# The last expert's token rows combined on ScalarE and VectorE, an earlier turn of the gathered rows, B, C and x among the first transfers, and B without its zero halves

## The chip, the cores and the metric

The kernel runs on one core of a Trainium2 chip. The metric is the device time of one launch in microseconds, the median of the runs shown below. All data are float32. The engines are TensorE (PE, with its weight loads PEld), VectorE (DVE), ScalarE (ACT), GpSimd (POOL) and SyncE (SP), and each runs its own list of instructions in order. They wait for each other on semaphores.

## The reference

Two layers on 256 tokens of 1024 channels. Each layer normalises, modulates, projects, runs a state-space head group beside a windowed attention, projects out and adds. Layer 0 then has a dense SwiGLU and layer 1 a top-2-of-8 expert SwiGLU. A last norm closes.

```python
for l in range(DEPTH):
    sh_m, sc_m, g_m, sh_f, sc_f, g_f = jnp.split(c_act @ w_ada[l] + b_ada[l], 6, axis=-1)
    proj = modulate(rms_norm(x, norm_mix_g[l]), sh_m, sc_m) @ w_in[l]
    y_ssm = s5_mixer(u_ssm, ..., b_re[l], b_im[l], c_re[l], c_im[l], ...)   # complex diagonal scan
    y_attn = swa_sink_attention(q, k, v, attn_sinks[l])
    x = x + g_m * (concat(rms_norm(y_ssm), rms_norm(y_attn)) @ w_out[l])
    h = modulate(rms_norm(x, norm_ffn_g[l]), sh_f, sc_f)
    f = dense_swiglu(h, ...) if l == 0 else moe_swiglu(h, w_router, w_gate, w_up, w_down)  # top 2 of 8
    x = x + g_f * f
return rms_norm(x, final_norm_g)
```

## The kernel before

**Weights.** SP loads all weights through `ring`, seven slots of 1 MB, in the order of a list `stream`. The first eight loads are the four modulation products `mod_quarters(0, 0)` to `(0, 3)` of layer 0 (two slots each). A slot is loaded again when its last reader has signalled.

**The start.** ACT and DVE work out small tables of the state space (`state_scalars`). POOL loads B (`b_raw`, which carries zeros in one half of its columns) and C, writes zeros to `products`, and loads the gate biases. DVE makes the powers of B in `b_chain` (four blocks of 1024 elements a partition in `b_pow`), then normalises x (`norm(0)`). PE runs three of the modulation products, turns half of `b_pow` with `w1_round(0)` (ACT copies it to `W1`), runs the fourth, joins all four (`mod_join`), and turns the normalised rows (`turn`). DVE and ACT modulate into `hT`. PE then turns the other half of `b_pow` (`w1_round(1)`), and projects (`project_u(0)`, `project_u(1)`). The powers of C (`c_chain` on DVE, `spread_c` on POOL) follow, and are wanted by `tp_round`.

**Between the layers.** In `norm(2)` ACT copies the fourth quarter of `W1` (`w1_copy_half(3)`) between the two tiles' squares, behind its wait for the second half of x. PE waits for that copy before it turns the first tile.

**The experts.** Eight jobs follow, one for each expert (and more if an expert has over 128 rows, which these inputs don't need: `more` is 0). A job is 42 steps k, each of one ring slot, and a step is two units of 1024 columns. For each unit ACT rounds the weights to `w_hi`, DVE subtracts (`w_lo`, line 1305), and PE runs six matmuls of 512 columns on `w_hi` and `w_lo`. There are four buffers (`SPLITS`), so ACT can write unit u once PE has left unit u-4. Steps 0 to 27 are gate and up, 28 to 41 down. After every fourth step PE turns a piece of `e_act` (line 1810, four transposes). At k = 34 PE turns the next job's token rows (`gather_rows`, line 1740, eight transposes). DVE modulates them at k = 37 (`gathered_mod`, eight instructions on `hg`) and makes `hg_lo` at k = 39, and ACT `hg_hi` at k = 38.

**The rows' way back.** At k = 1 ACT copies the product of the job before to `y_sb`, and POOL stores it in `products`. When the first seven experts' products are there, in job 7, POOL gathers each token's two rows into `acc` and `xn` (four indirect transfers) and combines them in `own_rows` with ten instructions of 128x1024: acc = acc g1, xn = xn g2, acc = acc + xn, acc = acc gate, xs = xs + acc, for each of two tiles. The last expert's product comes back through `scatter`, four matmuls at the end.

All eight jobs are in a loop on PE (ACT and DVE write job 0 out and loop over 1 to 7). Behind it stands an `If` whose first body is a loop over more jobs, and whose `Else` goes on to the end.

Of the kernel before, what the change touches and what calls it, by code (L numbers as in the profile page):

```python
# [19 lines left out]
P = 128  # L20
# [51 lines left out]
def build(nc, x, small, prm, b_in, c_raw, cst, w_ada, b_ada, w_in, w_glu, w_out, w_gate, w_up, w_down,  # L72
          moe_gate, moe_up, moe_down, final_g, out):
    with ExitStack() as ctx:
# [66 lines left out]
        b_raw = [place(f"b_raw{l}", [P, 2, 512], offset=(r_blk + 28672, r_tab + 16384)[l]) for l in range(DEPTH)]  # L141
        b_tmp = [place(f"b_tmp{l}", [P, 2, 512], offset=(r_blk + 24576, r_xn + 4096)[l]) for l in range(DEPTH)]
# [4 lines left out]
        tab_t = [place("tab_t0", [P, PAIRS, 32], offset=r_blk + 24576),  # L147
# [38 lines left out]
        zeros = place("zeros", [P, D], offset=r_blk + 20480)  # L186
# [52 lines left out]
        def par(l, name):  # L239
# [9 lines left out]
        c_in, params_in, const_in, x_in, bc_in, gbias_in, fg_in, stored = (  # L249
            sem(n) for n in ("c_in", "params_in", "const_in", "x_in", "bc_in", "gbias_in", "fg_in", "stored"))  # L250
# [9 lines left out]
        b_made, x_made, cw_ready, tp_zero, w1_psum, w1_out, tp_psum, tp_out = (  # L260
            sem(n) for n in ("b_made", "x_made", "cw_ready", "tp_zero", "w1_psum", "w1_out", "tp_psum", "tp_out"))
# [18 lines left out]
        zeros_set, zeros_out, x_rows_out, rows_known, listed, slots_in, rows_in, y_stored, own_in, moved, own_step, combined = (  # L280
            sem(n) for n in ("zeros_set", "zeros_out", "x_rows_out", "rows_known", "listed", "slots_in", "rows_in",
                             "y_stored", "own_in", "moved", "own_step", "combined"))
# [98 lines left out]
        def _(sp):  # L381
            sp.dma_start(smalls[:], small).then_inc(c_in, 16)

# [83 lines left out]
        def b_chain(ops, link, l):  # L467

            by_h = lambda v: v[:].rearrange("p m (q h) -> p m q h", h=32)
            src = by_h(b_raw[l])  # L470
            ops.tensor_copy(b_pow[:, :, :, LCH - 1, :], src)
            for i in range(LCH - 2, -1, -1):
                dst = b_pow[:, :, :, i, :]
                ins = power_step(ops, link, dst, src, by_h(b_tmp[l]), lam(l), (lis[:, l, 1, :], lis[:, l, 2, :]))
                if i:
                    link(ins)
                src = dst
            ins.then_inc(b_made, 1)
# [22 lines left out]
        def _(pool):  # L501
            link = chain(pool, pool_step)

            def load_params(l):

                pool.dma_start(b_raw[l][:], b_in[l]).then_inc(bc_in, 16)
                pool.dma_start(c_pow[l][0][:], c_raw[l]).then_inc(bc_in, 16)
# [32 lines left out]
            pool.wait_ge(params_in, 16)  # L540
            load_params(0)
# [18 lines left out]
            pool.wait_ge(gbias_in, 48)  # L560
            load_gate(gate_f1, b_ada[1, G_F * D:(G_F + 1) * D], gbias_in)
# [3 lines left out]
            pool.wait_ge(bc_in, 64)  # L565
            b_chain(nc.gpsimd, link, 1)
# [42 lines left out]
            def own_rows(jobs, src):  # L609
# [1276 lines left out]
```

## Time and profile before

| | us |
|---|---|
| median of 3 runs | 1545.49 |
| the runs | 1545.38, 1545.49, 1550.74 |
| the profiled execution, its own time | 1551.21 |
| its span | 1549.0 |
| PE busy | 1472.1 (95%) |
| DVE busy | 1226.3 (79%) |
| ACT busy | 952.0 (61%) |
| POOL busy | 180.3 (12%) |

The profiled execution is one run; its span is what the trace covers, and its own time holds what lies around it as well. A busy PE in this table includes the overlap of pipelined matmuls, so that idle gaps are read from the waits and the chain, not from 95%.

### The profile page before, as it was taken

How to read it: one execution, taken by the hardware profiler on the slowest of the kernel's cores; microseconds unless marked ns; L12 is line 12 of the kernel's file. 1: busy time of each engine (PE TensorE's matmuls, PEld its weight loads, DVE VectorE, ACT ScalarE, POOL GpSimd, SP SyncE). 2: the span in 40 equal slices, each digit the busy share in tenths (PEclk: the TensorE clock that was granted, in tenths of full speed). 3: DMA queues.
4: the chain of work that ended last, by engine and by line, in shares of the span. 5: the costliest groups of instructions: out<-in, count | busy, mean ns of one | idle time of the engine just before them, and what ended most of it. 6: DMA issues, size and time to landing. Idle time of an engine off the chain costs nothing.

```text
span 1549.0 us, 24643 instructions
## 1 busy us (share of the span) xinstructions
PE 1472.1 (95%) x9068; PEld 1181.6 (76%) x9068; DVE 1226.3 (79%) x1381; ACT 952.0 (61%) x1075; POOL 180.3 (12%) x166
## 2 busy tenths in 40 slices
PE   4999999999899989999999999999999999999796
PEld 1767499888787568878878878878878878877584
DVE  7835564436355489999999999999999999999997
ACT  3123333334413168878878878878878878877584
POOL 2300089203000010000000000000000000004400
PEclk9899999999999989999999999999999999999999
DMA  9574597777222479999999999999999999999891
GB/s 359 203 272 164 195 364 262 260 286 257 83 83 84 174 278 387 393 347 387 393 351 387 396 341 388 400 339 390 400 344 385 398 351 382 396 353 380 300 371 60
DMA packets 221346, 477.98 MB, mean 309 GB/s; under 512 B 7872, under 2 KB 40800, under 8 KB 221280
## 3 DMA queue, kind: packets, MB, share of 16 engines
q1 hardware_dynamic: 216336, 460.39, 81.8%
q0 software_dynamic: 4656, 16.27, 2.6%
q8 instruction: 44, 0.72, 0.2%
q10 hardware_dynamic: 288, 0.41, 0.1%
q14 instruction: 22, 0.18, 0.0%
HBM read 470.22 MB, written 6.83 MB: 308 GB/s over the span
## 4 chain that ended last, share of the span: by engine, by line
PE 87%; DVE 6%; DMA 2%; issue 2%; ACT 1%; SPq 1%; DVEq 0%; ACTq 0%
PE ps L1782 13%; PE ps L1784 13%; PE ps L1783 13%; PE ps L1797 6%; PE ps L1799 6%; PE ps L1798 6%; PE ps L1578 4%; PE ps L1651 3%; PE ps L1653 2%; PE ps L1655 2%; PE ps L1473 2%; PE ps L1365 2%; DVE w_lo L1305 2%; PE ps L1485 2%; PE ps L1810 2%
## 5 line engine op out<-in xcount | busy, mean ns | idle before, releaser
L1305 DVE TENSOR_TENSOR w_lo<-ring,w_hi 128x1024 fp32r<-128x1024 f32 x672 | 825.3, 1250 | 56.5 <-ACT w_hi L863 22.7
L863 ACT CAST w_hi<-ring 128x1024 fp32r<-128x1024 f32 x672 | 706.4, 1055 | 202.5 <-PE ps L1784 127.9
L1782 PE MATMUL ps<-w_hi,hg_hi 128*128 128x512 f32 x896 | 354.1, 395 | 15.9 <-DVE w_lo L1305 13.6
L1784 PE MATMUL ps<-w_lo,hg_hi 128*128 128x512 f32 x896 | 349.5, 390 | 0.0
L1783 PE MATMUL ps<-w_hi,hg_lo 128*128 128x512 f32 x896 | 349.0, 389 | 0.0
L1782 PEld LDWEIGHTS ps<-w_hi,hg_hi 128*128 128x128 f32 x896 | 168.3, 188 | 54.7 <-DVE w_lo L1305 19.0
L1784 PEld LDWEIGHTS ps<-w_lo,hg_hi 128*128 128x128 f32 x896 | 168.2, 188 | 35.7
L1783 PEld LDWEIGHTS ps<-w_hi,hg_lo 128*128 128x128 f32 x896 | 168.4, 188 | 33.5
L1797 PE MATMUL ps<-w_hi,eT_hi 128*128 128x512 f32 x448 | 178.5, 398 | 5.3 <-DVE w_lo L1305 5.2
L1798 PE MATMUL ps<-w_hi,eT_lo 128*128 128x512 f32 x448 | 174.6, 390 | 0.0
L1799 PE MATMUL ps<-w_lo,eT_hi 128*128 128x512 f32 x448 | 174.6, 390 | 0.0
L1158 DVE TENSOR_TENSOR w_lo<-ring,w_hi 128x1024 fp32r<-128x1024 f32 x44 | 67.1, 1532 | 60.5 <-ACT w_hi L784 60.5
L1797 PEld LDWEIGHTS ps<-w_hi,eT_hi 128*128 128x128 f32 x448 | 84.1, 188 | 28.3 <-DVE w_lo L1305 12.1
L1651 PE MATMUL ps<-hT_hi,w_hi 128*128 128x256 f32 x352 | 101.6, 289 | 0.3 <-DVE w_lo L1158 0.3
L1655 PE MATMUL ps<-hT_hi,w_lo 128*128 128x256 f32 x352 | 100.3, 285 | 0.0
L1653 PE MATMUL ps<-hT_lo,w_hi 128*128 128x256 f32 x352 | 100.3, 285 | 0.0
L607 POOL DMA_DIRECT2D products<-y_sb x8 | 4.5, 561 | 818.1 <-ACT y_sb L854 812.6
L1799 PEld LDWEIGHTS ps<-w_lo,eT_hi 128*128 128x128 f32 x448 | 84.1, 188 | 18.0
L1798 PEld LDWEIGHTS ps<-w_hi,eT_lo 128*128 128x128 f32 x448 | 84.2, 188 | 16.2
L784 ACT CAST w_hi<-ring 128x1024 fp32r<-128x1024 f32 x44 | 45.6, 1048 | 79.4 <-PE ps L1655 60.8
L1365 PE MATMUL ps<-ring,c_pad 128*32 128x512 f32 x384 | 52.0, 656 | 24.3 <-DMA ring<-w_ada_dram 23.1
L1651 PEld LDWEIGHTS ps<-hT_hi,w_hi 128*128 128x128 f32 x352 | 68.2, 194 | 8.2 <-issue 6.9
(325 smaller groups left out, 1652.2 us busy)
## 6 DMA issues: line engine op xcount, KB each, us to landing
ring<-moe_gate_dram SPq DMA_DIRECT2D x112, 1024.0 KB, 9.3
ring<-moe_up_dram SPq DMA_DIRECT2D x112, 1024.0 KB, 9.1
ring<-moe_down_dram SPq DMA_DIRECT2D x112, 1024.0 KB, 6.3
ring<-w_ada_dram SPq DMA_DIRECT2D x48, 1024.0 KB, 11.0
ring<-w_gate_dram SPq DMA_DIRECT2D x11, 1024.0 KB, 8.3
ring<-w_up_dram SPq DMA_DIRECT2D x11, 1024.0 KB, 10.3
ring<-w_down_dram SPq DMA_DIRECT2D x11, 1024.0 KB, 8.4
ring<-w_in_dram SPq DMA_DIRECT2D x10, 1024.0 KB, 5.4
```

The source lines that it names most:

```text
L863: nc.scalar.copy(w_hi[(U0 + u) % SPLITS][:], ring[:, n % SLOTS, UNIT * (u % 2):UNIT * (u % 2) + UNIT]).then_inc(e_high, 1)
L1305: TTo(w_lo[(U0 + u) % SPLITS][:], ring[:, n % SLOTS, UNIT * (u % 2):UNIT * (u % 2) + UNIT], w_hi[(U0 + u) % SPLITS][:].bitcast(F32), ALU.s ...
L1365: ins = M(ps[32 * k:32 * k + 32, mod_bank(m), :], c_pad[:, 4 * half + k, :], w[:, k, :], start=(half == 0), stop=(half == 1))
L1651: M(o, hi[:, kk, part], hT_hi[:, kc, :], start=(kc == 0 and f == 0), stop=False, skip_group_check=True)
L1653: M(o, hi[:, kk, part], hT_lo[:, kc, :], start=False, stop=False, skip_group_check=True)
L1655: ins = M(o, lo[:, kk, part], hT_hi[:, kc, :], start=False, stop=(kc == KC - 1), skip_group_check=True)
L1782: M(bank, hg_hi[:, kk, :], hi[:, part], start=(kk == 0), stop=False)
L1783: M(bank, hg_lo[:, kk, :], hi[:, part], start=False, stop=False)
L1784: ins = M(bank, hg_hi[:, kk, :], lo[:, part], start=False, stop=(kk == KC - 1))
L1797: M(bank, eT_hi[:, f, :], hi[:, part], start=(f == 0), stop=False)
L1798: M(bank, eT_lo[:, f, :], hi[:, part], start=False, stop=False)
L1799: ins = M(bank, eT_hi[:, f, :], lo[:, part], start=False, stop=(f == FE_T - 1))
```

## The change

1. **Last job.** The loops on PE, ACT and DVE end with job 6. Job 7 is written out in the `Else` branch, behind the `If`. In it nothing is gathered for a next job. POOL keeps the four indirect transfers, and its ten instructions are gone: ACT scales `acc` by g1 (`own_scale`, at k = 16 and 18), and DVE runs six instructions (`own_rows`) at k = 19, 23, 27, 31, 35 and 38.
2. **Turn of the gathered rows.** PE turns them at k = 29 instead of 34, into banks 1 and 3 instead of 0 and 2; DVE modulates the first half at k = 32 and the second at k = 35, and makes `hg_lo` at k = 38 and 40. ACT makes `hg_hi` at k = 37.
3. **The start.** SP issues B and C ahead of all weights, and x behind the second ring load instead of the fourth. B has no zero halves (`b_c`, half the bytes); DVE's `b_chain` works on 512 elements a partition and stands behind `norm(0)`; ACT copies each power into `b_pow` in two parts, whose zero halves POOL sets. POOL's gate biases and its writes of zeros come behind `spread_c` of layer 0. On PE `turn_tile(0, 0)` stands ahead of the fourth join, and `w1_round(1)` behind `project_u(0)`. In layer 1 POOL has the same chain at half the width, and eight copies.
4. **Between the layers.** `w1_copy_half(3)` stands ahead of ACT's wait for the second half of x.

```diff
@@ norm, ACT @@
                 for t in range(TT):
+                    if n == 2 and t:
+                        w1_copy_half(3)
                     act.wait_ge(x_updated, 2 * (n - 1) + t + 1) if n else act.wait_ge(x_in, 16)
                     if n == 2:
                         act.wait_ge(cw_ready, 2 * (LCH + 1))
-                        if t:
-                            w1_copy_half(3)
@@ start, SP @@
             sp.dma_start(smalls[:], small).then_inc(c_in, 16)
+            sp.dma_start(b_c[0][0][:], b_in[0]).then_inc(bc0_in, 16)
+            sp.dma_start(c_pow[0][0][:], c_raw[0]).then_inc(bc0_in, 16)
...
-                if n == 3:
+                if n == 1:
                     sp.dma_start(xs[:], x[0].rearrange("(t p) d -> p t d", p=P)).then_inc(x_in, 16)
@@ start, ACT @@
             norm(0)
-            for cg in range(4):
-                if cg == 3:
-                    w1_copy(0)
-                mod_copy(0, cg)
+            act.wait_ge(b_zero, 1)
+            act.wait_ge(bc0_in, 32)
+            for k in range(LCH):
+                if k:
+                    act.wait_ge(b_made, k)
+                for p0, copied in ((0, b_half), (64, b_spread)):
+                    nc.scalar.copy(b_pow[p0:p0 + 64, :, :, LCH - 1 - k, p0 // 4:p0 // 4 + GROUP],
+                                   b_part(0, k, p0)).then_inc(copied, 1)
+                if k < 3:
+                    mod_copy(0, k)
+            w1_copy(0)
+            mod_copy(0, 3)
@@ start, DVE @@
-            dve.wait_ge(bc_in, 32)
-            b_chain(V, link, 0)
+            dve.wait_ge(bc0_in, 32)
             norm(0)
+            b_chain(V, dve, 0)
@@ own_rows, from POOL ... @@
-                pool.wait_ge(own_in, 16 * 2 * TT)
-                G = nc.gpsimd.tensor_tensor
-                link = chain(pool, own_step)
-                for t in range(TT):
-                    G(acc[:, t, :], acc[:, t, :], g1[:, t:t + 1].to_broadcast([P, D]), ALU.mult)
-                    link(G(xn[:, t, :], xn[:, t, :], g2[:, t:t + 1].to_broadcast([P, D]), ALU.mult))
-                    link(G(acc[:, t, :], acc[:, t, :], xn[:, t, :], ALU.add))
-                    link(G(acc[:, t, :], acc[:, t, :], gate_f1[:], ALU.mult))
-                    ins = G(xs[:, t, :], xs[:, t, :], acc[:, t, :], ALU.add)
-                ins.then_inc(combined, 1)
@@ ... to ACT ... @@
+            def own_scale(t):
+
+                act.wait_ge(own_in, 16 * 2 * TT)
+                A(acc[:, t, :], acc[:, t, :], ACT.Copy, scale=g1[:, t:t + 1]).then_inc(own_scaled, 1)
...
+                    if last and k in (16, 18):
+                        own_scale((k - 16) // 2)
-                    if k == 38:
+                    if k == 37 and not last:
                         gathered_high(job + 1)
@@ ... and DVE @@
+            def own_rows(t, step):
+
+                if step == 0:
+                    dve.wait_ge(own_scaled, t + 1)
+                    STT(acc[:, t, :], xn[:, t, :], g2[:, t:t + 1], acc[:, t, :], ALU.mult, ALU.add).then_inc(own_step, 1)
+                else:
+                    dve.wait_ge(own_step, 3 * t + step)
+                    dst, a, b, op = ((acc, acc, gate_f1[:], ALU.mult), (xs, xs, acc[:, t, :], ALU.add))[step - 1]
+                    TTo(dst[:, t, :], a[:, t, :], b, op).then_inc(own_step, 1)
...
+            OWN_AT = {19: (0, 0), 23: (0, 1), 27: (1, 0), 31: (0, 2), 35: (1, 1), 38: (1, 2)}
...
-                    if k == 37:
-                        gathered_mod(job + 1)
-                    if k == 39:
-                        gathered_low(job + 1)
+                    if last and k in OWN_AT:
+                        own_rows(*OWN_AT[k])
+                    if not last:
+                        if k in (32, 35):
+                            gathered_mod(job + 1, (k - 32) // 3, 1 + 2 * ((k - 32) // 3))
+                        if k in (38, 40):
+                            gathered_low(job + 1, (k - 38) // 2)
@@ experts, PE (ACT and DVE alike) @@
-                    if k == 34:
+                    if k == 29 and not last:
                         gather_rows(job + 1)
-            with pe.Fori(0, E) as job:
+            with pe.Fori(0, E - 1) as job:
                 pe_one(job)
             with pe.If(more > 0):
-                with pe.Fori(E, JOBS) as job:
+                with pe.Fori(E - 1, JOBS) as job:
                     pe_one(job)
...
             with pe.Else():
-                scatter(E, last_scattered)
+                pe_one(E - 1, last=True)
+                scatter(E, last_scattered, E)
```

On PE, between the third modulation product and the state-space turns, the order before was this (`b_pow` is `w1_round`, `ring,c_pad` the modulation products, `mod_part` the joins, `xn` the turn, `ring,hT` `project_u`):

```order
L1407 MATMUL ps<-k_st,b_pow 128x128 x15
...
L1378 MATMUL ps<-k_st,mod_part 128x1 [waits mod_copied]
L1378 MATMUL ps<-k_st,mod_part 128x1 x3
L1392 MATMUL ps<-k_st,xn 128x128 [waits normed,w1_out]
L1392 MATMUL ps<-k_st,xn 128x128 x7
L1392 MATMUL ps<-k_st,xn 128x128 [waits normed]
L1392 MATMUL ps<-k_st,xn 128x128 x7
L1407 MATMUL ps<-k_st,b_pow 128x128 [waits b_made,hT_act,hT_dve]
L1407 MATMUL ps<-k_st,b_pow 128x128 x15
L1485 MATMUL ps<-ring,hT 32x256 [waits hT_dve,slot1_loaded]
```

The fourth join now stands between the two turns, and the second `w1_round` behind the first 64 matmuls of `project_u`:

```order
L1428 MATMUL ps<-k_st,xn 128x128 [waits normed,w1_out]
L1428 MATMUL ps<-k_st,xn 128x128 x7
L1414 MATMUL ps<-k_st,mod_part 128x1 [waits mod_copied]
L1414 MATMUL ps<-k_st,mod_part 128x1 x3
L1428 MATMUL ps<-k_st,xn 128x128 [waits normed]
L1428 MATMUL ps<-k_st,xn 128x128 x7
L1527 MATMUL ps<-ring,hT 32x256 [waits hT_dve,slot1_loaded]
...
L1527 MATMUL ps<-ring,hT 32x256 x35
L1444 MATMUL ps<-k_st,b_pow 128x128 [waits b_half,b_spread,hT_act,hT_dve]
L1444 MATMUL ps<-k_st,b_pow 128x128 x15
```

So PE reads `hT` as soon as its first channels are there, and the second turn of B no longer stands ahead of it.

On DVE, at the end of a looped job, steps 37 to 39 read like this before (`hg` is the next job's rows):

```order
L1305 TENSOR_TENSOR w_lo_137<-ring,w_hi_133 128x1024 [waits e_high]
L1284 ISA
L1285 TENSOR_SCALAR hg<-ps,mod_a,mod_s 128x128 [waits gathered]
L1285 TENSOR_SCALAR hg<-ps,mod_a,mod_s 128x128 x3
L1284 REGISTER_ALU
L1285 TENSOR_SCALAR hg<-ps,mod_a,mod_s 128x128 [waits gathered]
L1285 TENSOR_SCALAR hg<-ps,mod_a,mod_s 128x128 x3
L1304 REGISTER_ALU
L1305 TENSOR_TENSOR w_lo_138<-ring,w_hi_134 128x1024 [waits e_high]
```

Now the first four of the eight stand behind step 32 (the other four behind step 35):

```order
L1333 TENSOR_TENSOR w_lo_143<-ring,w_hi_139 128x1024 [waits e_high]
L1299 ISA
L1301 TENSOR_SCALAR hg<-ps,mod_a,mod_s 128x128 [waits gathered]
L1301 TENSOR_SCALAR hg<-ps,mod_a,mod_s 128x128 x3
L1332 REGISTER_ALU
L1333 TENSOR_TENSOR w_lo_140<-ring,w_hi_136 128x1024 [waits e_high]
```

The eight instructions stood in one row, and are now two pieces with six units of `w_lo` between them.

And in the written-out job 7, DVE's steps 19 to 21 hold the first of the six new instructions, where before there was none:

```order
L1333 TENSOR_TENSOR w_lo_141<-ring,w_hi_137 128x1024 [waits e_high]
L1315 SCALAR_TENSOR_TENSOR acc<-xn,g_162,acc 128x1024 [waits own_scaled]
L1333 TENSOR_TENSOR w_lo_142<-ring,w_hi_138 128x1024 [waits e_high]
L1333 TENSOR_TENSOR w_lo_143<-ring,w_hi_139 128x1024 [waits e_high]
L1333 TENSOR_TENSOR w_lo_140<-ring,w_hi_136 128x1024 [waits e_high]
L1333 TENSOR_TENSOR w_lo_141<-ring,w_hi_137 128x1024 [waits e_high]
L1348 TENSOR_TENSOR e_act<-e_sil,ps 128x512 [waits e_silu]
```

## Rows read from the trace of the kernel before

**Rows 1.** The page's first line and its chain that ended last.

```profile
span 1549.0 us, 24643 instructions
PE 87%; DVE 6%; DMA 2%; issue 2%; ACT 1%; SPq 1%; DVEq 0%; ACTq 0%
```

**Rows 2.** Windows of two jobs: length, busy of PE, PEld, DVE, ACT, POOL, clock, DMA, GB/s.

```profile
657.31:777.10 119.79, 119.14 (x542) 98.03 (x541) 112.39 (x109) 96.28 (x102) 2.46 (x2) 1.00 1.02 376
1375.93:1511.97 136.04, 122.17 (x542) 97.28 (x541) 129.88 (x109) 96.32 (x102) 36.60 (x16) 1.00 0.95 347
```

**Rows 3.** w_lo in the same two windows: count, busy, mean ns, idle before.

```profile
L1305 DVE TENSOR_TENSOR w_lo<-ring,w_hi 128x1024 fp32r<-128x1024 f32 x85 | 102.2, 1222 | 7.4 <-ACT w_hi L863 2.8
L1305 DVE TENSOR_TENSOR w_lo<-ring,w_hi 128x1024 fp32r<-128x1024 f32 x85 | 119.9, 1439 | 6.2 <-ACT w_hi L863 2.6
```

**Rows 4.** Timeline of POOL and of DVE in job 7: start, length, in us.

```profile
1421.63 1.89 POOL L621 TENSOR_TENSOR acc<-acc,g 128x1024 f32<-128x1024 f32 x1 [8.73 <-DMA xn<-products,row_u]
1448.73 3.24 POOL L625 TENSOR_TENSOR xs<-xs,acc 128x1024 f32<-128x1024 f32 x1
1384.36 4.62 DVE L1305 TENSOR_TENSOR w_lo<-ring,w_hi 128x1024 fp32r<-128x1024 f32 x4
1427.96 18.45 DVE L1305 TENSOR_TENSOR w_lo<-ring,w_hi 128x1024 fp32r<-128x1024 f32 x6
```

**Rows 5.** The chain in order of time, end of one job and two turns: start, length.

```profile
780.74 1.06 ACT w_hi L863
783.30 2.32 DVE hg L1285 x7
786.80 0.50 PE ps L1797
831.40 0.44 PE ps L1810 x4
842.77 0.44 PE ps L1810 x4
```

**Rows 6.** Timeline of PE: a stall, then the border of two looped jobs.

```profile
667.01 0.50 PE L1797 MATMUL ps<-w_hi,eT_hi 128*128 128x512 f32 x1 [0.65 <-DVE w_lo L1305]
678.12 0.39 PE L1799 MATMUL ps<-w_lo,eT_hi 128*128 128x512 f32 x1
678.35 0.39 PE L1782 MATMUL ps<-w_hi,hg_hi 128*128 128x512 f32 x1
```

**Rows 7.** Timeline of the end: PE past the loop, prices of ACT and DVE.

```profile
1534.66 3.70 PE L1757 MATMUL ps<-y_sb,selT 128*128 128x512 f32 x8 [1.48 <-ACT y_sb L854]
1542.53 1.04 ACT L659 ACTIVATE xn<-xs 128x1024 f32<-128x1024 f32 x1
1542.86 1.29 DVE L916 SCALAR_TENSOR_TENSOR xn<-xs,rstd,gate_m 128x1024 f32<-128x1024 f32 x1
```

**Rows 8.** DMA issues (KB each, us to landing): start, experts; window of 10 us.

```profile
products<-zeros POOLq DMA_DIRECT2D x1, 512.0 KB, 8.8
ring<-moe_gate_dram SPq DMA_DIRECT2D x112, 1024.0 KB, 9.3
20.00:30.00 10.00, 4.53 (x20) 0.40 (x16) 9.52 (x13) 3.24 (x5) 0.00 (x0) 1.00 1.05 392
```

**Rows 9.** Timeline of the start, PE, PEld and DVE.

```profile
35.50 0.13 PEld L1365 LDWEIGHTS ps<-ring,c_pad 128*32 128x32 f32 x4 [0.36 <-DMA ring<-w_ada_dram]
42.68 1.90 DVE L953 TENSOR_SCALAR hT<-ps,mod_a,mod_s 128x256 f32<-128x256 f32 x4 [1.30 <-PE ps L1392]
49.12 15.12 PE L1485 MATMUL ps<-ring,hT 128*32 128x256 f32 x256
```

**Rows 10.** The chain in order of time: layer 0's gap, then the border of the layers.

```profile
183.16 19.69 DMA ring<-w_gate_dram
420.98 1.02 ACT W L694
422.04 1.97 PE ps L1392 x8
```

More of the change, by code:

```diff
@@ L140, in build @@
         b_pow = place("b_pow", [P, 2, PAIRS, LCH, 32], offset=r_tab)
[L141 to L142 removed]
+        b_c = [[place(f"b_c{l}_{k}", [P, 2, 256], offset=(r_blk + 24576 + 2048 * k if l == 0 else
+                                                            (r_tab + 16384, r_xn + 4096)[k // 2] + 2048 * (k % 2)))
+                for k in range(LCH)] for l in range(DEPTH)]
         c_pow = [[place(f"c_pow{l}_{i}", [P, 2, 256],
@@ L465, in lam, with b_part, b_chain @@
             return sv["lr"][:, l, :].unsqueeze(1).to_broadcast([P, 2, PAIRS])
[L467 to L478, printed above, removed]
+        def b_part(l, k, p0):
+            return b_c[l][k][p0:p0 + 64].rearrange("p m (q h) -> p m q h", h=GROUP)
+        def b_chain(ops, eng, l):
+            link = chain(eng, (b_step0, b_step1)[l])
+            by_h = lambda v: v[:].rearrange("p m (q h) -> p m q h", h=GROUP)
+            for k in range(1, LCH):
+                power_step(ops, link, by_h(b_c[l][k]), by_h(b_c[l][k - 1]), by_h(chain_t), lam(l),
+                           (lis[:, l, 1, :], lis[:, l, 2, :])).then_inc(b_made, 1)
+                eng.wait_ge(b_made, (LCH - 1) * l + k)
         def c_chain(ops, eng, link, l, powers):
@@ L854, in products_out, with act_job @@
                     nc.scalar.copy(y_sb[:, 512 * h:512 * h + 512], ps[:, 6 + h, :]).then_inc(y_out, 1)
-            def act_job(job, first=False):
+            def own_scale(t):
+                act.wait_ge(own_in, 16 * 2 * TT)
+                A(acc[:, t, :], acc[:, t, :], ACT.Copy, scale=g1[:, t:t + 1]).then_inc(own_scaled, 1)
+            def act_job(job, first=False, last=False):
                 for k in range(PER_JOB):
@@ L891, in _ @@
                 nc.scalar.copy(selT[:].rearrange("p t n -> p (t n)"), ps[:, 4, 0:T]).then_inc(selT_ready, 1)
+                for t in range(TT):
+                    own_scale(t)
                 products_out(JOBS)
             with act.Else():
+                act_job(E - 1, last=True)
                 products_out(E)
@@ L1297, in _, with dve_one @@
             find_rows()
-            def dve_one(job, first=False):
+            OWN_AT = {19: (0, 0), 23: (0, 1), 27: (1, 0), 31: (0, 2), 35: (1, 1), 38: (1, 2)}
+            def dve_one(job, first=False, last=False):
                 for k in range(PER_JOB):
@@ L1310, in dve_one @@
                     if k == 0 and first:
-                        gathered_mod(0)
-                        gathered_low(0)
+                        for h in range(2):
+                            gathered_mod(0, h, 2 * h)
+                        for h in range(2):
+                            gathered_low(0, h)
                         V.memset(ps[:, 6:8, :], 0.0).then_inc(zeroed, 1)
@@ L1337, in _ @@
                 choose(JOBS - 1, sel_last)
-                dve.wait_ge(combined, 1)
+                for t in range(TT):
+                    for step in range(3):
+                        own_rows(t, step)
             with dve.Else():
-                dve.wait_ge(combined, 1)
+                dve_one(E - 1, last=True)
+            dve.wait_ge(own_step, 3 * TT)
             for t in range(TT):
@@ L1444, in _ @@
             mod_quarters(0, 3)
-            for cg in range(4):
+            for cg in range(3):
                 mod_join(0, cg)
+            pe.wait_ge(w1_out, 1)
+            turn_tile(0, 0)
+            mod_join(0, 3)
+            turn_tile(0, 1)
             for l in range(DEPTH):
-                pe.wait_ge(w1_out, (1, 4)[l])
-                if l == 0:
-                    turn(0)
-                else:
+                if l:
+                    pe.wait_ge(w1_out, 4)
                     turn_tile(2, 0)
@@ L1531, in score @@
                         ins.then_inc(scores, 1)
+                project_u(0)
                 if l == 0:
@@ L1536, in _ @@
                     w1_round(1)
-                project_u(0)
                 if l:
@@ L1762, in _, with pe_one @@
             turn_last(2 * TT)
-            def pe_one(job):
+            def pe_one(job, last=False):
                 for k in range(PER_JOB):
```

100 lines of the change are left out of this document (52 added, 48 removed).

## The prediction, as it was written before the run

> **What bounds the kernel now.** I read the page's first part and the chain that ended last. PE holds 87% of the chain, DVE 6%, a DMA 2% [rows 1]. So a microsecond is saved only where PE idles, or where it has less to do. Next I cut the trace into expert jobs, because they are two thirds of the time. Six jobs in a row take 119.8 us, and the seventh border to border takes 136.0, with the same 542 PE records in it [rows 2]. That is 16.3 us in one place. The grouped lines show what differs: `w_lo` takes 1222 ns in the one and 1439 ns in the other, over 85 instructions [rows 3]. The timeline says when. POOL's ten combining instructions run from 1421.6 to 1452.0, and inside them six `w_lo` took 18.45 us, about 3.0 each, against 4.62 for four in a row elsewhere [rows 4]. Both engines work on two SBUF tensors then, and DVE falls behind PE, whose waits in that window name `w_lo`.
>
> Then the 119.8 itself. From one piece of `e_act` turned to the next, four steps take 11.37 us [rows 5]; of that some 0.49 is the turn, so a step without one costs 2.72 and a unit 1.36. A job without any stall is 42 steps (114.2), seven turns (3.4) and the turn of the gathered rows (0.9): 118.5. So 1.27 us per job is stall. Its place is in the chain: ACT, then seven more of `hg`, then `w_lo`, then PE [rows 5]; PE idles 0.65 there [rows 6], starts slowly behind it, and stalls a little once more behind `hg_lo`.
>
> How late may DVE be? The buffer of unit u+4 comes free 0.2 us into unit u+1; ACT needs 1.06, DVE 1.22, hand-overs 0.1. PE wants the unit 3 x 1.36 = 4.08 later. That leaves about **1.5 us of slack**. DVE in a row needs 1.13 a unit ((4.62 - 1.22)/3 [rows 4]), so it wins back 0.23 a unit, ACT some 0.36. Eight `hg` of 2.6 us exceed 1.5; four of 1.3 do not.
>
> **The change, part by part.**
>
> *POOL's ten instructions go: -16.3.* The four indirect transfers stay, and landed at 1421.6 [rows 4]. Step 16 of ACT is near 1436 (job 7 begins near 1396, a step with its share of turns is 2.84, and ACT is 4 units ahead), so `own_scale` doesn't wait.
>
> *Their work on ACT and DVE: +0.9.* ACT gets two instructions of 1.04 and DVE six of 1.14 to 1.29 [rows 7], 2.1 and 7.2 in all. Over four steps DVE has 8 x 1.13 and two of 0.68 (`e_act`, `eT_lo`), 10.4 of 11.37, so an added one overdraws by about 0.2, and five times that stays inside the 1.5 of slack, except around step 18, where ACT has its second copy, `eT_hi` and the first one's rest together (about 1.8 late) just ahead of DVE's first. Bounds: 0 if all is absorbed, and the full 9.3 if none is; by the slack it is near the lower end, 0.9.
>
> *The gathered rows in two pieces: 8 stalls x 1.27 = -10.2* (jobs 0 to 6 by the split, job 7 because nothing is gathered). Step 35 comes with `eT_lo` of step 34 behind it and reaches 1.5 late at most, so at most 0.1 a job stays. *Job 7 no longer turns rows: -0.9.*
>
> *The border of jobs 6 and 7: +2.5.* The three engines now leave the loop and jump over the `If` body in the middle of the work. Lower bound 0.1: at the looped border PE goes from 678.12 to 678.35, its normal step [rows 6]. At the end of the kernel, where the same jump was, PE had 1.48 us of idle [rows 7], but the DMA engines were empty; under load a 1 MB transfer needs 9.3 us to land [rows 8]. That is the upper bound, for an instruction fetch that must queue. The exit row is the nearest, so I take it and a surcharge of one microsecond for full queues. ACT and DVE jump at the same border, and their delay beyond 1.5 falls together with PE's own.
>
> The Trainium skill (Runtime: NRT & Kernel Launch, Instruction fetch mechanics) says that a taken branch out of the fetched window waits for a DMA fetch of the target. Advanced Engine Details and Errata (Control Flow Timing) has about 108 ns for a compare-and-branch. By the second alone this term would be 0.1 and the total 2.4 us less; the looped border's 0.23 us agrees with it, but no row of a jump under load decides between them.
>
> *The start: -6.2.* The early loads share the DMA engines at 392 GB/s [rows 8]. B loses 256 KB, and products' 512 KB [rows 8] and two gate loads of 512 KB each move behind 60 us: 1.83 MB, 4.7 us. So the eighth load, for which PE waited at 35.5 [rows 9], lands near 30.8. Is B's chain ready by then? x has 4.0 MB up to its own end and lands near 13; DVE's scalars end at 16.5 as before; both tiles of the norm 2.8; three power steps at 2.1 (0.69, 0.42, 0.42 and 0.69 in C's chain): 25.7; ACT's last two copies 1.2: 26.9; `w1_round(0)` 3.1: 30.0. It fits, barely. Then product 1.9, three joins 2.7, turn 1.0, join 0.9, turn 1.0: DVE starts `hT` near 38.3 instead of 42.68 [rows 9], 4.4 earlier. `project_u` no longer waits for `w1_round(1)`: it starts with the first channels near 39.5 instead of 49.12 [rows 9] and hides 1.9 us of `hT`'s making. It costs 7.5, `w1_round(1)` 3.3, the second half 7.5, so 57.9 instead of 64.1. DVE's chain of C, with 20.1 us of work behind `hT`, ends near 60.3 instead of 66.5, just in time for the end of `drive(0)` (61.6). POOL's gates land by some 70, 6 us or more ahead of DVE's first need (82.6 before, about 76 now). If x landed as late as before, 24.6, the chain would end 9 later and take the gain with it: bounds -7 and 0. I take the bytes.
>
> *Layer 0's gap: -0.7.* At 183.2 PE's chain hangs on a load for 19.7 us [rows 10], beside which POOL loads gates, B and C; B is 256 KB shorter. Bounds 0 and 2 (POOL's chain of half width also touches `w_lo` less).
>
> *Layer border: -2.0.* ACT's copy began at 420.98 and PE's turn at 422.04 [rows 10]. Moved ahead of the wait it ends near 419.7, with tile 0's `xn` (419.6). PE then needs 1.97 for the turn and 1.7 for a quarter of `W1`, and tile 1's `xn` is ready at 423.5, as its square starts 0.9 earlier: the second turn starts at 423.6 instead of 425.7. Bounds 0.9 and 2.2.
>
> **The sum.** -16.3 + 0.9 - 10.2 - 0.9 + 2.5 - 6.2 - 0.7 - 2.0 = **-32.9**. The profiled execution's own time is 1551.2 (its span 1549.0 [rows 1]), which gives 1518.3; the median of the runs is 5.7 lower, so **1512.6**.
>
> **The rivals.**
> *The start hides nothing* (x late, or B's chain and ACT's copies longer than the transfers they replace). The bytes speak against it, the three microseconds at stake in the chain above for it. Time 1518.8.
> *DVE is full in job 7.* It is busy 112.4 of 119.8 [rows 2], and 9.3 of added work could show in full: 8.4 more, 1521.0. Against it: the slack of 1.5, and `hg`'s 3.9 that leave.
> *The jump costs a loaded queue:* 9.3 instead of 2.5, 1519.4. For it: the DMA engines are full at 1.02 [rows 2] at that border.
> *The jobs don't get shorter, since DMA bounds them.* 44 MB in 118.5 us with the gathers is 380 GB/s; 376 [rows 2] is today's, 392 was reached [rows 8], and no engine waits for a load. Then the 10.2 is lost: 1522.8.
> *Slower:* job 7 is now straight code, some five 16 KB pieces of instructions over its 119 us (the dense layer, straight too, fetched at that rate). Each would have to stop PE for over 6.6 us to eat 32.9; at the 9.3 of a loaded landing it is 46, and the kernel ends near 1559. Against it: the dense layer ran with PE busy throughout.
> Beside the fetch rule above (the Trainium skill, Runtime: NRT & Kernel Launch), the same section calls straight code's fetch mostly hidden; no run here shows it for job 7.
>
> **How the numbers follow.** Forecast (1508 to 1516) 0.50; start 0.12; DVE 0.13; jump 0.12; DMA bound 0.05; better than all of it (no cost of the jump, more in the dense layer: 1506 to 1508) 0.06; slower 0.02. The range 1506 to 1522 leaves out little beyond the last two and combinations of the others. Half a percent, 7.7 us, is about what a measurement of this kernel tells from no change: faster 0.96, within it 0.02, slower 0.02.
>
> **What would show it.** `w_lo` near 1.22 us in all of job 7, with no POOL record of `acc`; looped jobs of 118.5; no wait of PE on `w_lo` near step 37; a gap of PE of 2 to 3 us between jobs 6 and 7; `project_u` near 39.5 and the end of `drive(0)` near 61.6; the first turn of layer 1 about 9 us earlier than before. I am wrong if DVE's six instructions show as PE waits beyond 2 us, if x lands after 16.5, or if the border gap exceeds 4 us.

## The result and the profile after

The changed kernel took 1525.83 us in the median (four runs, 1522.6 to 1531.5), the kernel before 1547.99 in the same comparison. The ratio is **0.9851, 95% interval 0.9836 to 0.9866**: 23 us faster, where I had forecast 33. (The ratio is not that of the two medians, which would give 22; for the runs below the two ways differ by up to 3 us.) The forecast of 1512.6 and its range (1506 to 1522) are both missed.

The page of the changed kernel, first line and chain, against [rows 1]:

```profile
span 1529.7 us, 24400 instructions
PE 92%; DVE 4%; DMA 2%; ACT 1%; issue 1%; SPq 0%; DVEq 0%; ACTq 0%
```

PE's share of the chain rose from 87 to 92%. What was taken away was waiting, as meant. Next the windows of a looped job, of a stretch as long that ends with job 7's first turn of `e_act`, and of job 7 from there to its last matmul (columns as in [rows 2]):

```profile
818.73:937.28 118.55, 118.55 (x541) 98.19 (x540) 111.99 (x109) 96.18 (x102) 2.46 (x2) 1.00 1.02 380
1298.87:1417.43 118.56, 114.35 (x513) 94.21 (x512) 106.29 (x104) 91.29 (x96) 6.52 (x6) 0.99 1.01 374
1417.43:1513.28 95.85, 95.85 (x437) 79.18 (x435) 90.91 (x85) 75.79 (x80) 0.00 (x0) 1.00 0.86 323
```

A looped job takes 118.55, just as worked out, and PE is busy in all of it. In the middle row PE misses 4.2 us: that is the border of jobs 6 and 7. In the last row it is busy throughout. `w_lo` and the new instructions, by form, between 1395 and 1513 (against [rows 3, 4]):

```profile
L1333 DVE TENSOR_TENSOR w_lo<-ring,w_hi 128x1024 fp32r<-128x1024 f32 x81 | 95.7, 1217 | 6.0 <-ACT w_hi L875 4.9
L1315 DVE SCALAR_TENSOR_TENSOR acc<-xn,g,acc 128x1024 f32<-128x1024 f32 x2 | 2.5, 1275 | 0.0
L1319 DVE TENSOR_TENSOR acc<-acc,gate_f 128x1024 f32<-128x1024 f32 x2 | 2.4, 1212 | 0.0
L1319 DVE TENSOR_TENSOR xs<-xs,acc 128x1024 f32<-128x1024 f32 x2 | 2.4, 1210 | 0.0
L866 ACT ACTIVATE acc<-acc,g 128x1024 f32<-128x1024 f32 x2 | 2.3, 1150 | 0.0
```

The 1439 ns of `w_lo` in job 7 are 1217, and the added instructions cost PE nothing that one would look for: the six steps from the first turn of `e_act` to the seventh were 81.71 us before and are 65.63 now (11.36, 11.37, 11.36, 11.43, 11.40, 8.70).

So the experts' own terms came in, and the loss is elsewhere. Here is the border, in the changed kernel's timelines of PE, DVE and ACT, with one window of 1 us at its end (columns as in [rows 2]):

```profile
1389.51 0.39 PE L1842 MATMUL ps<-w_lo,eT_hi 128*128 128x512 f32 x1
1394.11 0.77 PE L1825 MATMUL ps<-w_hi,hg_hi 128*128 128x512 f32 x1 [4.21 <-DVE w_lo L1333]
1395.53 0.63 PE L1825 MATMUL ps<-w_hi,hg_hi 128*128 128x512 f32 x1
1397.67 0.40 PE L1825 MATMUL ps<-w_hi,hg_hi 128*128 128x512 f32 x1
1384.72 2.35 DVE L1333 TENSOR_TENSOR w_lo<-ring,w_hi 128x1024 fp32r<-128x1024 f32 x2
1391.43 4.63 DVE L1333 TENSOR_TENSOR w_lo<-ring,w_hi 128x1024 fp32r<-128x1024 f32 x4 [4.36 <-ACT w_hi L875]
1385.92 1.06 ACT L875 CAST w_hi<-ring 128x1024 fp32r<-128x1024 f32 x1 [0.36 <-PE ps L1842]
1394.00:1395.00 1.00, 0.89 (x2) 0.82 (x3) 1.00 (x2) 0.00 (x0) 0.65 (x1) 0.50 1.01 311
```

DVE stands still for 4.36 us, although the first `w_hi` of job 7 is ready at 1386.98, as DVE stops (it does four in a row when it comes back). PE stands for 4.21, and its next matmuls then take 0.63 instead of 0.39: the granted clock has fallen from 1.00 to 0.50, that is from 2.4 to 1.2 GHz, during the standstill. The two together cost 5.9 us (the stretch between the first turns of `e_act` in jobs 6 and 7 is 124.48, a looped one 118.55). The row names DVE's `w_lo` as what PE waited for. But the first `w_lo` ends at 1392.66, 1.45 us before PE starts, so it was something else. ACT's border cost nothing: its idle time there is 0.36, and 0.30 to 0.36 in the steps before. I had 2.5, and had called a gap above 4 us a sign that the prediction is wrong.

And here is the start, PE of the changed kernel, against [rows 9]:

```profile
26.08 1.94 PE L1401 MATMUL ps<-ring,c_pad 128*32 128x512 f32 x8 [0.77 <-DMA ring<-w_ada_dram]
30.10 3.65 PE L1444 MATMUL ps<-k_st,b_pow 128*128 128x128 f32 x16 [2.08 <-ACT b_pow L724]
33.67 2.68 PE L1401 MATMUL ps<-ring,c_pad 128*32 128x512 f32 x16
44.49 5.85 PE L1527 MATMUL ps<-ring,hT 128*32 128x256 f32 x96
66.60 0.65 PE L1469 MATMUL ps<-chain_t,k_st 32*32 32x128 f32 x8 [1.84 <-DVE chain_t L498]
36.00:44.00 8.00, 8.00 (x51) 7.72 (x48) 1.34 (x8) 0.59 (x1) 0.00 (x0) 0.67 1.07 374
65.00:70.00 5.00, 3.40 (x70) 2.81 (x71) 4.93 (x9) 0.00 (x0) 4.50 (x7) 0.60 0.13 47
```

The third product (26.08) is 4.0 earlier than before, so the bytes did what they should. But PE then waits 2.08 for ACT's copies of B, runs the next stretch at a granted clock of 0.67, and later waits for DVE's chain of C with the clock at 0.60. In the end `project(0)` starts at 79.45, where it had started at 77.89: nothing is gained here, in this execution, which is also the slowest of the four (1531.5).

### The profile page after: what moved, and what is told of

Same layout as the page of the kernel before. It is cut to its first block, busy times and chain, and to the rows that moved or that the text cites. A ratio compares the mean times of both kernels' runs of the same rounds, so it can differ in the third digit from the quotient of the medians.

```text
span 1529.7 us, 24400 instructions
## 1 busy us (share of the span) xinstructions
PE 1469.7 (96%) x9060; PEld 1184.5 (77%) x9060; DVE 1196.3 (78%) x1376; ACT 957.2 (63%) x1083; POOL 147.9 (10%) x163
## 4 chain that ended last, share of the span: by engine, by line
PE 92%; DVE 4%; DMA 2%; ACT 1%; issue 1%; SPq 0%; DVEq 0%; ACTq 0%
PE ps L1825 13%; PE ps L1827 13%; PE ps L1826 13%; PE ps L1840 7%; PE ps L1842 7%; PE ps L1841 7%; PE ps L1620 4%; PE ps L1693 3%; PE ps L1695 3%; PE ps L1697 3%; PE ps L1401 2%; PE ps L1515 2%; DMA ring<-w_ada_dram 2%; PE ps L1853 2%; PE ps L1716 1%; PE ps L1718 1%
## 5 line engine op out<-in xcount | busy, mean ns | idle before, releaser
L1333 DVE TENSOR_TENSOR w_lo<-ring,w_hi 128x1024 fp32r<-128x1024 f32 x672 | 804.2, 1221 | 54.4 <-ACT w_hi L875 26.2
L1175 DVE TENSOR_TENSOR w_lo<-ring,w_hi 128x1024 fp32r<-128x1024 f32 x44 | 59.9, 1366 | 66.7 <-ACT w_hi L791 66.7
```

Of the source, the lines that this page charges most:

```text
L1333: TTo(w_lo[(U0 + u) % SPLITS][:], ring[:, n % SLOTS, UNIT * (u % 2):UNIT * (u % 2) + UNIT], w_hi[(U0 + u) % SPLITS][:].bitcast(F32), ALU.s ...
```

## The experiments

In every experiment the time is compared with the kernel before, run on the same chip; its median was 1550.71 beside e1 to e4, 1549.9 beside e5 to e8, and 1548.92 beside e9 to e12.

### Each part alone: e1, e2, e9

e1 is the kernel before with part 3 alone, e2 with parts 1 and 2 alone, e9 with part 4 alone (the diff shown ahead of the prediction, cut by its parts).

> The kernel before with part 3 alone (B, C and x first, B without zero halves, POOL's loads later, the new order of PE around the turn, layer 1's chain at half width). My prediction gave this part -6.2 and -0.7, so a ratio to the kernel before of 0.9955. Theory A, from the trace after: the loads do come 4 us earlier, but PE waits 2.1 us for ACT's last copies of B, runs the stretch behind that wait on the lower clock level, and then waits 5 us for DVE's chain of C; the end of the second drive is 1.6 us later than before, and layer 0's gap 0.9 later. Then this kernel is slower than before by 2 to 3.5 us in the profile, ratio 1.001 to 1.003. Theory B: the start gains and the loss in the trace after is one of a single execution; then the ratio is 0.995 to 0.997.

Measured: 1547.06, ratio **0.9984** (0.9975 to 0.9993), 2.5 us faster. By the medians it is 3.7. Neither theory holds: it is a gain, but a third to a half of what I had given the part (-6.9). The 5 us of waiting for DVE's chain in theory A were misread, too: PE's idle time there was 1.84 in the row above, and is 1.34 in e1.

> The kernel before with parts 1 and 2 alone (last job written out, its token rows on ScalarE and VectorE, the gathered rows in two pieces). Prediction: -16.3 + 0.9 - 10.2 - 0.9 + 2.5 = -24.0, ratio 0.9845. By the trace after the border of jobs 6 and 7 costs 5.9 and the combining almost nothing: -16.3 - 10.2 - 0.9 + 5.9 + 0.1 = -21.4, ratio 0.986. If the parts don't add up (theory B: the start and the experts share something), it lies outside 0.984 to 0.988.

Measured: 1528.39, ratio **0.9853** (0.9838 to 0.9868), -22.8. The interval holds both the -24.0 of the prediction and the -21.4 of the trace; the trace decides: -26.7 in the jobs and +5.5 at the border, -21.2 together.

> The kernel before with part 4 alone: w1_copy_half(3) ahead of ACT's wait for the second half of x between the layers. I predicted -2.0 (0.9 to 2.2). In the traces of the changed kernel the stretch from the last rows of layer 0 to the first drive of layer 1 takes 26.3 to 27.8 where that of the kernel before took 28.9 and 29.1. Theory A: 26.6 to 27.8 here too, ratio 0.9985 (-1.5 to -2.5). Theory B (the gain needs the chain of B at half width on POOL as well): the stretch stays near 28.9 and the ratio at 1.

Measured: 1547.06, ratio **0.9989** (0.9980 to 0.9999), -1.7. From DVE's first `down_out` of the last rows to the first `drive` of layer 1 it takes 26.35 us, as against 28.86: the mechanism is as predicted, a little larger than the 2.0, and needs no other part. Theory A holds, with the stretch just below its 26.6.

### The changed kernel again: e5

> The changed kernel once more, unaltered, to learn how far its start differs from execution to execution. Theory A: what differs is the clock level on which PE runs its chain ahead of hT; in the first trace it fell from 2.4 to 1.2 GHz near 38 us (and even w_1 turns at 30.1 took 3.65 instead of 3.04); in another execution it falls elsewhere, and the end of the second drive lies between 73 and 78 while everything between 80 and 1385 stays the same. The ratio to the kernel before is then 0.983 to 0.985. Theory B: the start is the same in each execution (end of the second drive within 0.5 us of 77.7).

Measured: 1522.85 (1522.36 to 1525.48), ratio **0.9829** (0.9815 to 0.9842). Start of `project(0)`: 75.66, against 79.45 in the first trace of the very same kernel. PE's rows, and the windows that answer to those above:

```profile
64.09 0.42 PE L1469 MATMUL ps<-chain_t,k_st 32*32 32x128 f32 x8 [2.28 <-DVE chain_t L498]
64.44 3.16 PE L1475 MATMUL ps<-CW,b_pow 128*32 128x128 f32 x64
36.00:44.00 8.00, 7.40 (x87) 6.94 (x91) 3.83 (x14) 2.52 (x5) 0.00 (x0) 1.00 1.07 373
65.00:70.00 5.00, 5.00 (x117) 3.87 (x113) 4.90 (x8) 0.00 (x0) 2.95 (x5) 0.66 0.56 92
1386.63 0.76 PE L1825 MATMUL ps<-w_hi,hg_hi 128*128 128x512 f32 x1 [4.68 <-DVE w_lo L1333]
```

From 36 to 44 the clock is 1.00 here and was 0.67 there, and `hT` begins at 41.29 instead of 43.80. That is 2.5 of the 3.8 us between the two starts. Behind the wait for DVE's chain (2.28) the clock is low in both, for longer in the first trace, and that is the rest. So theory A holds for the start. Its second half doesn't: from `project(0)` to the first turn of `e_act` it took 502.2 us in the first trace and 498.0 here, so executions of one program differ by as much again behind the start, and the ratio is just below the 0.983. With part 3 in it, `project(0)` starts at 79.45, 75.66, 75.43 (e1), 74.86 (e3), 75.76 (e6), 77.91 (e7) and 75.36 (e8), mean 76.3; without it at 77.89, 75.53 (e2) and 76.61 (e9), mean 76.7. One trace of each would have told a loss of 1.6 or a gain of 2.5.

### What the border costs: e3, e6, e7, e8

e3 takes the `If` and its first body out of PE, DVE and ACT (it leaves out the jobs for experts with over 128 rows). e7 does it on DVE alone, e8 on PE alone. e6 keeps all and exchanges the bodies:

```diff
-            with pe.If(more > 0):
+            with pe.If(more < 1):
+                pe_one(E - 1, last=True)
+                scatter(E, last_scattered, E)
+            with pe.Else():
                 with pe.Fori(E - 1, JOBS) as job:
                     pe_one(job)
...
-            with pe.Else():
-                pe_one(E - 1, last=True)
-                scatter(E, last_scattered, E)
```

> The changed kernel without the If on PE, DVE and ACT: job 7's straight code stands directly behind the loop, and the body for more than 128 rows of an expert is left out (these inputs never take it). Theory A (the jump over the body costs the time of a fetch): the gap of 4.2 us and the 1.5 us of slow matmuls behind it go, 5.6 us faster than the changed kernel, and PE's first matmul of job 7 starts within 0.5 us of job 6's last. Theory B (what costs is leaving the loop and entering straight code that has to be fetched, jump or not): the gap stays at 4 us or more.

> The changed kernel with the two bodies of the If exchanged on PE, DVE and ACT: the written-out job 7 comes directly behind the loop, and the body for more rows behind it. All of the computation is kept. Theory A (a taken branch over a long body costs a fetch of 4.2 us, and the same branch at the end of the kernel costs little, since PE waits there for y_sb anyway): 4.5 to 5.9 us faster than the changed kernel, ratio to the kernel before 0.980 to 0.981. Theory B (the jump costs the same wherever it stands): within 1.5 us of the changed kernel.

e3: 1519.42, ratio **0.9798** (0.9784 to 0.9811). e6: 1517.24, ratio **0.9808** (0.9788 to 0.9828). Against the changed kernel in the same comparison (e5, 1522.85) the exchange is worth 5.6 us by the medians, as theory A of e6 had it, and 3.3 by the ratios, whose intervals overlap; the traces decide. In e3 and e6 the stretch from the first turn of `e_act` in job 6 to that in job 7 takes 118.55, like that of a looped job, so the border costs nothing. It is straight code in both, entered for the first time; theory B of e3 (entering straight code is what costs) falls. From the last matmul of job 7 to the end it is 16.4 us in e6 and in the changed kernel, 16.2 before and 16.0 in e3. So in e6, where the jump stands at the end, it adds 0.4 at most, and e6 gets the whole gain without leaving anything out.

> The changed kernel with the If taken out of DVE alone; PE and ACT keep it. Theory A (PE pays for its own branch, in parallel with DVE's): PE's gap between job 6 and 7 stays near 4 us, now with w_lo of job 7 long ready, and DVE has no gap of its own but fills its four buffers. Theory B (DVE's fetch alone is what PE waits for, as the chain names it): the gap shrinks below 1 us.

> The changed kernel with the If taken out of PE alone; DVE and ACT keep it. DVE stood 4.36 us from 1387.07 and was then 1.6 us ahead of PE, so under theory A (each engine pays its own fetch) PE's gap is near 3.0 us (DVE's 4.36 less its lead of 2.7, plus one w_lo of 1.2), less than the 4.21 of the changed kernel. Theory B (the fetches of PE and DVE share one queue and delay each other): DVE's own gap shrinks to under 3 us when PE's fetch is not beside it.

e7, PE and DVE, and then e8, PE and DVE (one execution each, 1526.46 and 1521.91):

```profile
1388.09 0.76 PE L1816 MATMUL ps<-w_hi,hg_hi 128*128 128x512 f32 x1 [4.40 <-issue]
1383.51 2.52 DVE L1333 TENSOR_TENSOR w_lo<-ring,w_hi 128x1024 fp32r<-128x1024 f32 x2 [0.19 <-ACT w_hi L875]
1392.15 1.22 DVE L1333 TENSOR_TENSOR w_lo<-ring,w_hi 128x1024 fp32r<-128x1024 f32 x1 [6.13 <-ACT w_hi L875]
```

```profile
1383.50 0.77 PE L1825 MATMUL ps<-w_hi,hg_hi 128*128 128x512 f32 x1 [3.96 <-DVE w_lo L1333]
1382.12 4.63 DVE L1333 TENSOR_TENSOR w_lo<-ring,w_hi 128x1024 fp32r<-128x1024 f32 x4 [5.42 <-issue]
```

In e7 DVE goes through the border without a gap, fills its four buffers and then waits for PE; PE stands for 4.40, and the releaser is now "issue": nothing in the program held it. In e8 it is the other way: DVE stands for 5.42 with "issue", and PE waits for it. So each engine pays for its own branch, side by side. Theory A of e8 had PE's gap at 3.0; it is 3.96, because DVE's standstill was a microsecond longer this time. Here PE starts 0.15 us behind the first `w_lo`, where it had started 1.45 behind it with its own branch. Theory B of e8 falls: DVE's standstill didn't shrink. The stretches of the border cost +5.9 (first trace), +7.8 (e5), +5.5 (e2), +5.7 (e4), +7.5 (e7), +6.7 (e8).

The DMA queues hint at what they wait for. The changed kernel between 1375 and 1400, then e6 and e8 in the same window:

```profile
q8 instruction: 2, 0.03, 0.5%
q14 instruction: 5, 0.04, 0.4%
```

```profile
q8 instruction: 1, 0.02, 0.3%
q14 instruction: 1, 0.01, 0.1%
```

```profile
q14 instruction: 5, 0.04, 0.4%
```

Between 800 and 918, in the loop, there is none. In e8, where PE has no branch, queue 8 has none either, and DVE still stands: so queue 8 seems to carry PE's instructions, and queue 14 DVE's among others. Cut finer, queue 8's first packet lies in 1391 to 1392, while PE stands (1389.90 to 1394.11), and queue 14's first two in 1388 to 1390, while DVE stands (1387.07 to 1391.43). They go beside the weights' transfers, at a DMA share of 0.98. That a branch costs the time, e3 and e6 show; that the time is the fetch of its target, these packets make likely, and no run shows how the time divides between the fetch and its queueing.

### The start: e4, e10, e11, e12

e4 moves `w1_round(0)` behind `project_u(0)` and `w1_round(1)` behind `project_u(1)`, with ACT's copies behind them.

> The changed kernel with PE's w1_round(0) moved behind project_u(0), w1_round(1) behind project_u(1), and ACT's copies of W1 behind its part of hT. Theory A: PE no longer waits for ACT's copies of B ahead of hT; hT starts near 38 instead of 43.80, DVE's chain of C ends near 61, PE has no idle of 5 us there, and the end of drive(1) comes near 74 instead of 77.7: 3 to 4 us faster than the changed kernel. Theory B (the fourth product's loads hold PE until 33.7 anyway): hT starts at 42 or later and the time stays within 1 us.

Measured: 1529.29, ratio **0.9872** (0.9856 to 0.9888), slower than the changed kernel. PE in e4:

```profile
28.75 1.93 PE L1401 MATMUL ps<-ring,c_pad 128*32 128x512 f32 x8 [0.87 <-DMA ring<-w_ada_dram]
31.38 1.94 PE L1401 MATMUL ps<-ring,c_pad 128*32 128x512 f32 x8 [0.70 <-DMA ring<-w_ada_dram]
33.24 5.28 PE L1414 MATMUL ps<-k_st,mod_part 128*128 128x1 f32 x24
65.05 5.38 PE L1536 MATMUL ps<-U,W 128*128 128x64 f32 x32 [2.11 <-ACT W L685]
```

Theory B holds for the start (DVE's `hT` begins at 42.90), but the time isn't within its 1 us: it is 3.5 slower. The eighth load lands at 31.4 (I had 30.8), so the turns of B had been free cover for it; moved away, they made PE wait for ACT's copy of `W1` later, ahead of `drive(0)`. `project(0)` starts at 81.93.

The next three stand on e6. e10 changes ACT's order, e11 PE's, e12 both:

```diff
-                if k < 3:
+                if k < 2:
                     mod_copy(0, k)
+            mod_copy(0, 2)
             w1_copy(0)
@@ PE @@
                 if l == 0:
+                    mod_quarters(0, 4)
                     tp_round(0, 0, 0)
                 drive(1)
                 for n in range(len(UNITS)):
-                    if l == 0 and n < 6:
+                    if l == 0 and 0 < n < 6:
                         mod_quarters(0, 4 + n)
```

> The kernel with the exchanged bodies of the If (e6), and at the start ACT makes its last two copies of B ahead of mod_copy(0, 2), for which it has to wait for PE's third product. Theory A (this order costs the wait of 2.08 us ahead of w1_round(0)): w1_round(0) begins within 1 us of the third product's end, the fourth product runs when its loads land (31.4 for the last, by e4), hT starts 1.5 us earlier and so does all behind it: 1.5 us faster than e6. Theory B (the wait is cover for the loads of the fourth product, and the clock decides the rest): no earlier than e6 by more than 0.5 us in the same state of the clock.

> The kernel with the exchanged bodies of the If (e6), and on PE the modulation product mod_quarters(0, 4) stands between drive(0) and the first tp_round instead of behind drive(1). PE there idles 1.3 to 2 us for DVE's chain of C and runs the next 3.6 us on the lower clock level. Theory A: the 1.9 us of the product fill the gap, the granted clock stays at 1.0, and tp_round takes 1.9 instead of 3.6: the first product of q or k starts 3 us earlier than in e6 (75.8), and the kernel is 3 us faster, ratio 0.979. Theory B (the clock falls there whatever PE does, or DVE's chain is only met later): less than 1.5 us.

> The kernel with the exchanged bodies of the If (e6) and both edits of the start: ACT's copies of B ahead of mod_copy(0, 2), and mod_quarters(0, 4) ahead of the first tp_round. Theory A (both waits cost, one behind the other): 4 to 5 us faster than e6, near 1513. Theory B (the chain of C on DVE takes 22.5 us from hT in any case, so the second gain is that of the first edit again): no faster than the better of the two alone.

e10: 1517.85, ratio **0.9789** (0.9770 to 0.9809), `project(0)` at 73.18 (e6: 75.76); 2.6 us earlier where theory A had 1.5; the medians alone don't tell it from e6. e11: 1515.67, ratio **0.9776** (0.9762 to 0.9789), at 75.15, although its `hT` came as late as in the first trace. e12: **1511.07** (1509.34 to 1515.66), ratio **0.9758** (0.9740 to 0.9775), at 70.71. PE of e10, then of e12 with its window:

```profile
28.03 3.49 PE L1445 MATMUL ps<-k_st,b_pow 128*128 128x128 f32 x16 [0.37 <-ACT b_pow L724]
31.45 1.92 PE L1402 MATMUL ps<-ring,c_pad 128*32 128x512 f32 x16
61.52 0.42 PE L1470 MATMUL ps<-chain_t,k_st 32*32 32x128 f32 x8 [1.33 <-DVE chain_t L498]
61.88 3.59 PE L1476 MATMUL ps<-CW,b_pow 128*32 128x128 f32 x64
```

```profile
60.80 1.93 PE L1402 MATMUL ps<-ring,c_pad 128*32 128x512 f32 x16
63.01 1.93 PE L1476 MATMUL ps<-CW,b_pow 128*32 128x128 f32 x64
60.00:65.00 5.00, 5.00 (x100) 3.10 (x103) 4.93 (x9) 0.00 (x0) 4.44 (x7) 1.00 0.52 170
65.00:70.00 5.00, 5.00 (x98) 4.60 (x95) 4.90 (x7) 2.72 (x4) 1.36 (x3) 1.00 1.08 385
```

In e10 the wait of 2.08 is 0.37, and `project_u` begins at 39.39, where the prediction had 39.5; but PE then idles 1.33 for DVE's chain, and the matmuls behind that idle time take 3.59. In e12 a product of 1.93 stands in the gap, the clock stays at 1.00, and the same matmuls take 1.93. From the start of `project_u` to `project(0)` it takes 33.7 and 33.8 us in e6 and e10, and 30.3 and 30.7 with the product in the gap (e11, e12). Theory A of e11 and e12 holds: the two waits are separate, and the second costs its own length and 1.7 us of slow matmuls behind it. By the medians e12 is 12 to 15 us faster than the changed kernel (1522.85 and 1525.83) and 38 faster than the kernel before.

## Why the prediction was wrong, step by step

The table sets the terms beside what the traces measured. "Ahead of job 0" is the first turn of `e_act` in job 0: 580.32 before and 579.05 in e2, mean 579.7; 581.62, 573.68, 575.87, 572.64, 575.40 and 571.25 with the change (the changed kernel, e5, e3, e6, e7, e8), mean 575.1. With a spread of 10 us among six traces this mean is rough; e1 and e9, by their ratios, sum to -4.2.

| term | predicted | measured |
|---|---|---|
| POOL's ten instructions and their new places | -15.4 | -16.1 |
| eight stalls of the gathered rows, and no turn in job 7 | -11.1 | -10.7 (8 x 1.22, 0.9) |
| border of jobs 6 and 7 | +2.5 | +5.5 to +7.8 |
| start, layer 0's gap, layer border | -8.9 | -4.6 in the mean, from +1.9 to -8.4 |
| own time of the profiled execution of the kernel before to its median | -5.7 | -0.5 to -3.2 |

- **POOL and DVE.** Right, mechanism and size. The rival "DVE is full in job 7" is out: the six steps take 65.62 where five of 11.37 [rows 5] and one of 8.63 (the last of them before) would take 65.5, so the added work costs PE 0.1 to 0.2 where I had 0.9. The rival "slower" is out as well: job 7 is straight code now, with four packets in queue 8 from 1417 to 1513, and PE is busy in all of that stretch.
- **Two pieces.** Right: 118.55 for 118.5. The stall is gone, which fits the slack of 1.5 us worked out from [rows 4, 5]; but the rows are also turned five steps earlier and into other banks, and no run has the two pieces without that. The DMA rival falls, with 380 GB/s in the row above where 376 had stood.
- **The border: the first step that failed.** "The exit row is the nearest, so I take it and a surcharge of one microsecond". That row came from a place where PE waited for `y_sb` in any case, so it was no price at all: PE's idle time there is 1.48, 1.78 and 1.24 us with the jump (before, e1, e9) and 1.16 in the traces of e3 and of the changed kernel, without it. So the jump added 0.1 to 0.6 to another wait, at a DMA share of 0.03 (1533 to 1536 before). The rival of a loaded queue had the mechanism, with 9.3 where standstills of 3.7 to 5.4 were measured, and it left out that the clock falls during the standstill and gives another 1.7 to 3.2 us away. That the load is what makes the difference between the two places is argued, not shown: no run has this jump in the middle with the queues empty. The Trainium skill (Runtime: NRT & Kernel Launch, Instruction fetch mechanics) has a taken branch out of the fetched window wait for a fetch of its target. The trace agrees for PE and DVE, by e3, e6 and the instruction packets, and shows no such wait for ACT. The Trainium skill (Advanced Engine Details and Errata, Control Flow Timing) has about 108 ns for a compare-and-branch. That fits the looped border, where PE keeps its step of 0.23 us [rows 6], but not this one.
- **The start: the second step that failed.** The loads came as computed (31.4 for 30.8), and so did B's chain (its last instruction ran from 25.91 to 26.6, where I had 25.7). Missed was that ACT makes `mod_copy(0, 2)` ahead of its last two copies, and so waits for the third product with them; I had added the copies as if they were free to go. ACT in the changed kernel:

```profile
28.09 0.59 ACT L677 COPY mod_part<-ps 128x512 f32<-128x512 f32 x1 [2.31 <-PE ps L1401]
28.70 1.26 ACT L724 COPY b_pow<-b_c 64x512 f32<-64x512 f32 x2
```

That costs PE 2.1 us, of which e10 takes 1.7 away. Then "just in time" for the chain of C: it takes 22.8 us from `hT` to the first `tp_round` (41.29 to 64.09) where I had 22.0, and starts later, so PE idles 1.2 to 2.3 and pays 1.6 to 2.9 of low clock behind it. e12 removes both and comes out at 70.71; the forecast's own sum (drive(0) at 61.6, then 8.1 and a product of 1.9) gives 71.6. That this comes so near is in part luck: the first half of `project_u` took 8.15 for 7.5, and `w1_round(1)` 1.97 for 3.3. By itself the part gained 2.5 to 3.7 us (e1) where I had 6.9.
- **The layer border.** Right: 2.5 for 2.0, and 1.1 in executions in which `project_u` began on a low clock (8.08 instead of 7.14). Layer 0's gap, taken from PE's turn of the first tile (178.05 before) to the 97th matmul of the dense layer, scattered from 27.1 to 30.1 us in the eleven traces with the new start and from 29.2 to 30.1 in the three with the old: a gain of about 1.4 in the mean where I had 0.7, which these few traces don't secure.
- **The baseline.** I took 5.7 off because the median of three runs was 1545.49. In four comparisons the kernel before had 1547.99 to 1550.71. That alone is 2.5 us of the 13.2 missed; the border is 3 to 5, the start and gaps 4.3, and what is left is within the scatter between comparisons (in the second the changed kernel had 1522.85).

Open: why ACT's branch, over a body about as long (102 instructions in a job, DVE's has 109 [rows 2]), cost nothing in any trace. In the first trace no queue has an instruction packet from 1382 to 1387, where ACT passes it (its first `w_hi` of job 7 starts at 1385.92); in e7, where DVE has no branch, queue 14 still has three between 1375 and 1400, against one in e6.

## What to carry to other kernels

Put the body that is normally run directly behind the loop, and the rare one behind it; a branch over a long body in a stretch where the DMA engines are full can cost several microseconds on each engine that takes it (here on PE and DVE, not on ACT). Price such a jump by a row in which the engine waited for nothing else. A standstill of PE costs more than its length, as the matmuls behind it run slower, so that a short piece of independent work put into the gap gives back both; and before a gain is taken from earlier loads, walk each in-order engine's list for an instruction that waits ahead of the one you need.

## What the runs showed of the hardware

- PE and DVE stood for 3.7 to 5.4 us at a branch over the body of a job, each on its own, with instruction packets in queues 8 and 14 in that time; ACT did not. At the end of the kernel, at a DMA share of 0.03, the same jump added 0.1 to 0.6 us to a wait of PE.
- PE's granted clock falls from 2.4 to 1.2 GHz within or soon behind such a standstill, and for how long differs from execution to execution: 7 slow matmuls in the first trace, 12 in e8. The same program's start ended at 75.66 and at 79.45, with granted clocks of 1.00 and 0.67 from 36 to 44.
- An instruction of 1.2 us added to DVE every fourth step costs PE 0.03 to 0.07 us, though DVE is then busy for 90.91 of 95.85 us.
- Put into a gap of 1.3 us, a product of 1.9 us of PE kept the granted clock at 1.00, and the matmuls behind it took 1.93 instead of 3.59 (e12 and e10).
